# HGRN outputs two slots later, and block 2's input projections in two parts

**Trace summary.** How to read it: one execution, slowest core, us unless ns; L and a number is a source line. 1 busy time by engine, 2 the same in 40 slices (tenths; PEclk the granted TensorE clock), 3 DMA queues, 4 the chain that set the end, 5 groups by cost and what they waited for, 6 DMA issues and landing times.

```text
span 3015.0 us, 30760 instructions
## 1 busy us (share of the span) xinstructions
PE 2850.2 (95%) x12544; PEld 2119.9 (70%) x12544; DVE 1434.4 (48%) x2208; ACT 929.5 (31%) x1469; POOL 542.5 (18%) x506
## 2 busy tenths in 40 slices
PE   7999999999999998989999999999898998899998
PEld 4888888866666666856666678888356555488786
DVE  4764445344544455137621355543314876343444
ACT  4212121243433342024411243433111233252433
POOL 0101010023433333000011022320002543021211
PEclk9999999999999999998999999999995779999999
DMA  7454444130111011200122233332121111222221
GB/s 276 161 196 176 173 173 184 49 132 29 42 36 49 32 46 53 84 28 1 57 86 92 87 117 135 149 125 108 39 84 58 51 51 65 98 84 86 99 85 52
DMA packets 42910, 280.97 MB, mean 93 GB/s; under 512 B 4753, under 2 KB 4881, under 8 KB 16529
## 3 DMA queue, kind: packets, MB, share of 16 engines
q1 hardware_dynamic: 40464, 268.52, 24.0%
q10 hardware_dynamic: 2304, 10.49, 0.9%
HBM read 264.31 MB, written 14.68 MB: 93 GB/s over the span
## 4 chain that ended last, share of the span: by engine, by line
PE 82%; DVE 10%; ACT 5%; POOL 2%; issue 1%; DMA 0%; DVEq 0%; SPq 0%; POOLq 0%; ACTq 0%
PE ps L308 81%; POOL tb L2608 1%; DVE wb L2714 1%; POOL x L1317 0%; DVE at L1457 0%; DVE wb L2718 0%; POOL x L1316 0%; DMA x<-in_x 0%; ACT hd L1360 0%; DVE x L1446 0%; ACT hd L1358 0%; ACT x L1375 0%; PE ps L2782 0%; DVE xm L1175 0%; ACT L1368 0%
## 5 line engine op out<-in xcount | busy, mean ns | idle before, releaser
L308 PE MATMUL ps<-xs,wh 128*128 128x512 f32 (+1 forms) x3328 | 946.3, 370 | 16.1 <-DVE xs L888 13.9
L308 PEld LDWEIGHTS ps<-xs,wh 128*128 128x128 f32 x3328 | 603.0, 189 | 125.2 <-issue 22.1
L308 PE MATMUL ps<-xs,wl 128*128 128x512 f32 (+1 forms) x1664 | 612.4, 368 | 0.0
L308 PE MATMUL ps<-h,wh 128*128 128x512 f32 (+1 forms) x1408 | 391.0, 364 | 8.3 <-POOL h L1072 8.3
L864 DVE TENSOR_TENSOR wl<-w,wh 128x2048 fp32r<-128x2048 f32 (+3 forms) x122 | 267.1, 2190 | 247.0 <-ACT wh L858 247.0
L308 PEld LDWEIGHTS ps<-xs,wl 128*128 128x128 f32 x1664 | 314.9, 189 | 52.5
L858 ACT ACTIVATE wh<-w 128x2048 fp32r<-128x2048 f32 (+3 forms) x122 | 220.7, 1809 | 312.3 <-PE ps L308 280.4
L308 PEld LDWEIGHTS ps<-h,wh 128*128 128x128 f32 x1408 | 253.5, 189 | 51.6 <-POOL h L1072 10.0
L308 PE MATMUL ps<-h,wl 128*128 128x512 f32 (+1 forms) x704 | 256.0, 364 | 0.0
L308 PE MATMUL ps<-xp,w 128*128 128x512 f32 x512 | 230.4, 597 | 2.8 <-DMA w<-in_whf 2.8
L1072 POOL TENSOR_TENSOR h<-t,h 128x512 fp32r<-128x512 f32 x66 | 75.7, 1151 | 777.1 <-ACT h L988 777.1
(11 more groups left out here) (384 smaller groups left out, 3899.4 us busy)
## 6 DMA issues: line engine op xcount, KB each, us to landing
w<-in_adat SPq DMA_DIRECT2D x52, 1024.0 KB, 5.0
w<-in_f1i SPq DMA_DIRECT2D x22, 1024.0 KB, 6.4
w<-in_f2i SPq DMA_DIRECT2D x22, 1024.0 KB, 4.8
w<-in_f3i SPq DMA_DIRECT2D x22, 1024.0 KB, 4.8
s_tables<-t ACTq DMA_DIRECT2D x16, 640.0 KB, 3.0
cs<-s_tables SPq DMA_DIRECT2D x16, 640.0 KB, 4.0
w<-in_ada SPq DMA_DIRECT2D x8, 1024.0 KB, 9.3
w<-in_whf SPq DMA_DIRECT2D x8, 1024.0 KB, 4.8
```

The lines of the kernel that those rows point to most:

```text
L308: return e.matmul(out, l, r, start=st, stop=sp)
```

**Timings so far.**

| what | value |
|---|---|
| median of the runs | 3018.04 us |
| profiled execution, its own time / its span | 3016.84 us / 3015.0 us |
| TensorE busy | 2850.2 us, 95% |
| VectorE / ScalarE / GpSimd busy | 48% / 31% / 18% |
| mean granted TensorE clock | 0.956 |
| granted clock, 2240 to 2260 / 2260 to 2300 / 2300 to 2320 us | 0.92 / 0.50 / 0.59 |
| one split of 128x2048, ScalarE / VectorE | 1.8 us / 2.2 us |
| TensorE's waits for the shifted inputs of the compression (L2316) | 6.0 us in 2 |
| `c1k` weights, two transfers of 1,024 KB, issue to landing | 6.3 us (median) |

**Task.**

```python
h = rmsnorm(x, norm1_g[li]) * (1.0 + sc1) + sh1
z = h @ w_in[li]
zq, zkc, zvc, zks, zvs, zkw, zvw, zg, zs = jnp.split(z, cuts, axis=-1)
gates = jax.nn.sigmoid(zg.reshape(b, l, ATTN_HEADS, 3))
...
def compress_blocks(kv, pe, w1, w2):
    ...
    blocks = kv[:, idx] + pe[None, None, :, None, :]
    flat = blocks.transpose(0, 1, 3, 2, 4).reshape(b, n_cmp, KV_HEADS, CMP_BLOCK * HEAD_DIM)
    out = jax.nn.gelu(flat @ w1) @ w2
```

**Change tried.** HGRN's output goes from slots 0 and 1 to 2 and 3 of the next head, and the states two slots later. Block 2's normed input is written as `x2h` and `x2l`; all its projections use split operands, with two pairs of buffers `b2_half`; the first two weights are split at the end of the FFN before. The values' and gates' weights are one matrix of 280 columns, in two tiles. S5's inputs are projected ahead of the compression, the values behind its first layer; `rj` has one buffer for each half.

```diff
@@ hgrn_items
-                out += [("state", h, j, s) for j, s in {1: [(0, 0)], 3: [(0, 1)], 4: [(1, 0)], 5: [(0, 2)], 6: [(1, 1)],
-                                                        8: [(1, 2)]}.get(i, [])]
+                out += [("state", h, j, s) for j, s in {3: [(0, 0)], 5: [(0, 1)], 6: [(1, 0)], 7: [(0, 2)], 8: [(1, 1)],
+                                                        10: [(1, 2)]}.get(i, [])]
...
-                if i < 2 and h:
-                    out.append(("out", h - 1, i))
+                if i in (2, 3) and h:
+                    out.append(("out", h - 1, i - 2))
@@ act_ffn, at its end
+        if F.more.get("tables"):
+            for n in range(12, 16):
+                w.wait_ge(*tbW[n % 4].at(n))
+            for key in B2K[0:2]:
+                split_hi(e, w, key, b2_half)
         act_then(e, w, F, 3)
@@ dve_ffn
+                if F.more.get("tables") and n == len(F.groups) - 1 and q == 3:
+                    for k2_ in B2K[0:2]:
+                        split_lo(e, w, k2_, b2_half)
                 for m in (2 * q, 2 * q + 1):
@@ sp_b2
-        load(e, w, ("w2v", 0, 2048), (vnP, 3))
-        load(e, w, ("w2g", 0, 192), (vnP, 3))
-        for u in range(2):
-            load(e, w, ("w2s", u, 2048), (prP, "s", 2 * u + 1))
+        for key in B2K[3:6]:
+            load(e, w, key, (loV, key))
         for y in range(2):
             for i in range(2):
                 load(e, w, ("c1" + "kv"[y], i, 2048), (cpP, "h", y, 1))
+            if y == 0:
+                for key in B2K[6:]:
+                    load(e, w, key, (loV, key))
@@ act_b2, dve_b2
-        act_shift(e, w, "b2", KT, m2(0), x2, b2V, b2A)
+        act_norm3(e, w, b2_parts, bn)
...
-        dve_norm(e, w, "b2", xv, KT, b1a, f2_tmp[5], x2, b2V)
+        dve_norm3(e, w, b2_parts, bn)
@@ pe_b2, project
-                m = mm(e, b, wv[:, k, 128 * y:128 * y + 128], x2[:, k, :], k == 0, k == KT - 1)
+                m = pe_group3(e, b, wh, wl, slice(128 * y, 128 * y + 128), x2h, x2l, k, k == 0, k == KT - 1)
@@ pe_b2, values
-            for k in range(KT):
-                mm(e, b[:, 0:256], x2[:, k, 128 * i:128 * i + 128], wv[:, k, :], k == 0, k == KT - 1)
-            for k in range(KT):
-                m = mm(e, b[:, 256:280], x2[:, k, 128 * i:128 * i + 128], wgv[:, k, :], k == 0, k == KT - 1)
...
+        def values(i):
...
+                mm(e, b[:, 0:280], x2h[:, k, t], wh[:, k % 4, :], k == 0, False)
+                mm(e, b[:, 0:280], x2h[:, k, t], wl[:, k % 4, :], False, False)
+                m = mm(e, b[:, 0:280], x2l[:, k, t], wh[:, k % 4, :], False, k == KT - 1)
...
+        values(0)
         b = banks.take(w, "kc")
...
+        for i in range(1, 4):
+            values(i)
```

More of the change, by code:

```diff
@@ L194, in lay_out @@
     out["w2k"] = tiles(np.concatenate([seg[3], seg[5]], 1), 256)
-    out["w2v"] = tiles(np.concatenate([seg[4], seg[6]], 1), 256)
-    out["w2g"] = tiles(seg[7], 24)
+    vg = np.concatenate([seg[4], seg[6], seg[7]], 1)
+    out["w2vg"] = np.concatenate([tiles(vg[512 * i:512 * i + 512], 280) for i in range(2)], 0)
     out["w2s"] = tiles(seg[8], 256)
@@ L517, in build @@
     bn = [al("t", 512) for _ in range(3)]
+    x2h = rows(al("x2h", KT * TL, FR), KT)
+    back_to(len(held) - 1)
     XM2 = al("xm", KT * TL)
-    x2 = rows(XM2, KT)
     C2 = al("c2", NCST2 - 512)
@@ L524, in cst2 @@
         return C2[:, o:o + c]
+    x2l = rows(al("x2l", KT * TL, FR), KT)
+    back_to(len(held) - 1)
     mix, us = rows(al("mix", 8 * TL), 8), rows(al("us", 4 * TL), 4)
@@ L534, in build @@
     KC, VC = al("kc", 62), al("vc", 128)
-    rj = XM2[:, 0:16 * 62].rearrange("p (j h n) -> p j h n", j=16, h=2)
     SCc = XM2[:, 1024:1272]
@@ L539, in build @@
     PB = [XM2[:, 2560:3072], XM2[:, 3072:3584], XM2[:, 3584:4096], RP[2]]
+    rj = [al("rj", 1024)[:, 0:16 * 62].rearrange("p (j h n) -> p j h n", j=16, h=2) for _ in range(2)]
+    back_to(len(held) - 2)
     PT = [al("pt", 512) for _ in range(3)] + [RP[3]]
@@ L551, in build @@
     pe = vec("pe").rearrange("p (y j) -> p y j", y=2)
+    al("below", 1700)
+    b2_half = halves_of()
+    back_to(len(held) - 5)
     T5B = [al("cs", 1280) for _ in range(3)]
@@ L2227, in build @@
     nfV, finV = sig("last_norm"), sig("last_norm_sum")
+    B2K = [("w2q", 0, 2048), ("w2q", 1, 2048), ("w2k", 0, 2048), ("w2c", 0, 2048), ("w2s", 0, 2048), ("w2s", 1, 2048),
+           ("w2vg", 0, 1120), ("w2vg", 1, 1120)]
     sil2 = ring(f2_tmp[3:6])
@@ L2263, in build @@
     c2L = sig("c2", 16)
-    b2V, b2A = sig("b2_norm_dve"), sig("b2_norm_act")
+    b2_parts = [("b2", xv, TL, b1a, m2(0), f2_tmp[5], x2h, x2l)]
     prP = sig("b2_proj_pe")
@@ L2271, in sp_b2 @@
     def sp_b2(e, w):
-        for u in range(2):
-            load(e, w, ("w2q", u, 2048), (prP, "q", 2 * u + 1))
-        load(e, w, ("w2k", 0, 2048), (prP, "k", 1))
+        for key in B2K[0:3]:
+            load(e, w, key, (loV, key))
         w.wait_ge(*endN[0].at(*endN[1:]))
         e.dma_start(C2, dr["cst2"][:, 0:NCST2 - 512]).then_inc(*c2L.of("c2"))
-        load(e, w, ("w2c", 0, 2048), (prP, "c", 1))
-        load(e, w, ("w2v", 0, 2048), (vnP, 3))
-        load(e, w, ("w2g", 0, 192), (vnP, 3))
-        for u in range(2):
-            load(e, w, ("w2s", u, 2048), (prP, "s", 2 * u + 1))
+        for key in B2K[3:6]:
+            load(e, w, key, (loV, key))
         for y in range(2):
@@ L2303, in act_proj @@
                          scale=-0.125 if name[0] == "q" else 1.0).then_inc(*rpA.of(r))
+            if r in (1, 3, 5):
+                b2_half.give((B2K[r // 2],), (prP, "qqk"[r // 2], (1, 3, 1)[r // 2]))
+                split_hi(e, w, B2K[r // 2 + 2], b2_half)
+        b2_half.give((B2K[3],), (prP, "c", 1))
+        split_hi(e, w, B2K[5], b2_half)
+        for i in range(2):
+            w.wait_ge(*prP.at("s", i))
+            e.activation(us[:, i, :], banks("pr", "s", i), ACT.Copy).then_inc(*usA.of(i))
+        b2_half.give((B2K[4],), (prP, "s", 1))
+        w.wait_ge(*rpV.at(6, "sum"))
+        w.wait_ge(*cpV.at("v", 1, 1))
+        for y in range(2):
+            for j in range(1, 16, 2):
+                e.activation(rj[y][:, j, :, :], xk[:, y, :, 2 * j:2 * j + 481:16], ACT.Identity,
+                             bias=pe[:, y, j:j + 1]).then_inc(*cpA.of("r", y, j))
+        split_hi(e, w, B2K[6], b2_half)
+        for i in range(2, 4):
+            w.wait_ge(*prP.at("s", i))
+            e.activation(us[:, i, :], banks("pr", "s", i), ACT.Copy).then_inc(*usA.of(i))
+        b2_half.give((B2K[5],), (prP, "s", 3))
+        split_hi(e, w, B2K[7], b2_half)
+        for y in range(2):
+            for m in range(2):
+                w.wait_ge(*cpP.at("h", y, m))
+                e.activation(g1[:, y, m, :], banks("ch", y, m)[:, 0:62], ACT.Gelu_apprx_tanh).then_inc(*cpA.of("g", y, m))
         for i in range(4):
@@ L2345, in dve_proj @@
                                 ALU.add).then_inc(*rpV.of(r, "sum" if n + 1 == len(dsts) else n))
+            if r in (1, 3, 5):
+                split_lo(e, w, B2K[r // 2 + 2], b2_half)
         w.wait_ge(*prP.at("c", 1))
@@ L2351, in dve_proj @@
             e.tensor_copy(xk[64:128, 1, h, 0:511], b[E, 1:512]).then_inc(*cpV.of("v", h, 1))
-        for i in range(4):
+        split_lo(e, w, B2K[5], b2_half)
+        w.wait_ge(*rpV.at(6, "sum"))
+        w.wait_ge(*cpV.at("v", 1, 1))
+        for y in range(2):
+            for j in range(0, 16, 2):
+                e.tensor_scalar(rj[y][:, j, :, :], xk[:, y, :, 2 * j:2 * j + 481:16], pe[:, y, j:j + 1], None,
+                                ALU.add).then_inc(*cpV.of("r", y, j))
+        for key in B2K[6:8]:
+            split_lo(e, w, key, b2_half)
+        def values(i):
             z = vn[:, i, 256:280]
@@ L2383, in pe_b2, with parts @@
     def pe_b2(e, w):
+        def parts(key, nk=KT):
+            hi, lo = b2_half(key)
+            w.wait_ge(*loV.at(key))
+            return rows(hi[:, 0:key[2]], nk), rows(lo[:, 0:key[2]], nk)
         def project(key, y, name, free, ready=False):
-            ap, there = weight(key)
-            wv = rows(ap, KT)
-            w.wait_ge(*there)
+            wh, wl = parts(key)
             b = banks.take(w, "pr", *name)
@@ L2390, in project @@
                 if ready:
-                    w.wait_ge(*b2A.at("b2", k))
-                m = mm(e, b, wv[:, k, 128 * y:128 * y + 128], x2[:, k, :], k == 0, k == KT - 1)
+                    w.wait_ge(*nlV.at("b2", k))
+                m = pe_group3(e, b, wh, wl, slice(128 * y, 128 * y + 128), x2h, x2l, k, k == 0, k == KT - 1)
             m.then_inc(*prP.of(*name))
@@ L2411, in pe_b2 @@
         project(("w2c", 0, 2048), 1, ("c", 1), (cpV, "v", 1, 1))
[L2412 to L2416, removed]
-        for i in range(4):
-            b = banks.take(w, "vn", i)
-            for k in range(KT):
-                mm(e, b[:, 0:256], x2[:, k, 128 * i:128 * i + 128], wv[:, k, :], k == 0, k == KT - 1)
-            for k in range(KT):
```

(20 more changed lines are left out.)

**Predicted.** TensorE is busy for 95% of the span, so time falls only where its work shrinks or an empty stretch closes. HGRN's 24 us and block 2's 4 us sum to 28 us saved: 2990 us, range 2977 to 3003.

**Outcome.** The kernel now needs 1.0% less time.

The changed kernel took 2986.75 us (median of four runs, 2985.38 to 2987.24) against 3017.47 us before: ratio 0.9896, 95% interval 0.9879 to 0.9913. Its profiled execution took 2985.38 us with a span of 2983.5 us, 31.5 us less than the 3015.0 us before. TensorE is busy for 2813.8 us, 36.4 us less.

A forecast was written before the change was run, and what follows sets the result against it.

The forecast's parts named there:

- HGRN: HGRN's heads: seven TensorE waits for the last mask copy, 28.5 us, covered by over 7 us of ready work; 24 us saved.
- end of the FFN (two splits in front): End of the FFN before block 2: two weight splits ahead of the last accumulations delay its end by about 4 us.
- norm and first projection: Block 2's start: the norm needs 16 VectorE steps instead of 8, so the first projection ends about 6 us later.
- the other eleven projections: Block 2: a projection as eight split groups takes 5.4 us against 6.9 us plain; eleven save 16 us.
- values: Block 2's values: 96 records instead of 128 (21.0 us), 22 us expected at the low clock of 0.50; nothing gained.
- compression, its waits and its transfer: Block 2's compression: waits for shifted inputs (6.0 us) go, a new wait of 8 us for second-half weights comes.
- the pace of 0.19 us a record: Pace of the narrow matmuls, applied to the values' 96 records: 18 us, before allowing for the low clock.
- The new wait: Compression: second-half weights reuse the first half's slots, so their loads are issued only when it ends; 8 us.

**Why the prediction was right, and which of its steps were not.**

The forecast was 2990 us and the time 2986.75 us. That it came so near is in part luck, since two errors of opposite sign met in it: HGRN gave 12.2 us less than forecast, all that follows it 15.7 us more. The gain of 31.5 us between the profiled spans (30.7 us between the medians) comes two thirds from block 2 and one third from HGRN, where the forecast had 4 and 24. The largest single cause is that one of block 2's projections, written as split matmuls (three products of high and low parts in place of each plain f32 one), costs TensorE 5.4 us where the plain form costs 6.9 us: with one plain matmul of the high parts put back in place of each three and all else left, the kernel took 3001.88 us, 15.1 us more. With HGRN's old list put back alone it took 2997.37 us, which gives the HGRN part 10.6 us.

| stage | forecast, us | between the traces, us |
|---|---|---|
| HGRN | -24 | -11.8 |
| end of the FFN (two splits in front) | +4 | +4.9 |
| norm and first projection | +6 | +1.0 |
| the other eleven projections | -16 | -15.6 |
| values | 0 | -6.7 |
| compression, its waits and its transfer | +2 | -4.8 |
| between and behind (FFN, attention) | 0 | +1.5 |
| sum | -28 | -31.5 |

HGRN, forecast 24 us: the output block was to lie behind more than 7 us of TensorE work that is ready, so that the waits for the mask copy (28.5 us in seven) would go. Mis-sized by half, for two reasons.

- The work put in front was not all ready. In heads 1 to 6 the output block no longer waits (4.6 us a time before), but a projection ahead of it now waits 2.3 us for an earlier copy of the same line, one that ends just before it starts. By the kernel's code a projection waits only for its weights, its input and its accumulator bank, and a masked product's bank comes free with that copy; so I read it as the bank. No run tested that reading. Even so six heads together became 22.7 us shorter. The waits give 14.0 us of it. The output blocks, which had run at a granted clock of 0.50 to 0.66 behind the longer wait, give another 12.2 us, which the forecast had not counted: 28.3 us for the six before, 16.1 us at 1.00 now. In two of the six heads the projections behind the new wait ran at a lower clock (8.8 us for 16 records, mean 0.81, against 7.1 us), which takes 3.4 us back.
- The last head lost 10.9 us. The states start two slots later there too, but it has no next head whose projections could fill the slots, and the banks of the early mLSTM projections are released by VectorE steps queued behind the states. TensorE's waits there rose from 8.6 to 15.4 us, and its busy time from 59.8 to 63.7 us as the mean clock fell from 0.97 to 0.89. The forecast took head 7 for a head like the others. With the old slots for states and output in the last head alone the kernel took 2976.33 us, 10.4 us less; that the states and not the output are to blame is read from the trace and not tested apart.

The FFN's end, forecast as 4 us later because two weight splits stand in front of the last accumulations: it came 4.9 us later. Right in size; the two splits take 4.49 us on VectorE, ahead of the steps that follow the last matmuls. No run took the splits away.

The first projection, forecast to end 6 us later because the norm's VectorE steps double: it ended 1.0 us later (from the norm's start to its eviction 12.2 us against 11.2 us). The step that failed compared the ends of the two norms. Before, the norm was not what set that end: its steps took 5.4 us, and TensorE, which came out of 8.5 us of idling at a granted clock of 0.50, needed 9.5 us for the matmuls behind them. After, the slower norm hides that low clock, since TensorE keeps up with it.

The other eleven projections, forecast 16 us from 0.43 us a record, two to a plain matmul, against a group of three split ones every 0.68 us: 15.6 us. Right. The Trainium skill, "FP8 and Floating Point Precision", TensorE Precision Notes, has a true FP32 matmul as four passes of high and low products; the trace's times agree with that, 0.86 us for a plain one of 512 columns against 0.68 us for the three products that are written out here.

Values and compression, forecast as no gain and 2 us lost: 6.7 and 4.8 us gained. The step that failed is the pace of 0.19 us a record, taken for the values from the compression's narrow matmuls (64 of 62 columns in 12.09 us). That stretch was mostly at half clock; at full clock the same 64 take 7.26 us, 0.11 us each. And the values' 280 columns take 0.13 us at full clock and 0.23 us at half: 14.2 us for all 96, where 20.9 us had gone before and 22 us were expected. The clock did fall where it was expected to, but came back some 4 us into the values. The compression's own first half, left at 12.09 us in the forecast, gained 4.8 us by the same clock.

The new wait, for the compression's second-half weights whose loads now wait for the first half to end, was forecast at 8 us and measured 7.45 us. What the forecast left out is its second cost, the half clock behind it, at which the compression's second half took 13.88 us, as it had in the kernel before, and not 7.3 us. With the second half's weights loaded ahead of the values' both went, and a smaller wait of 1.58 us came ahead of the values, with about 6 us at half clock behind it: 11.6 us less from the norm to the attention, and 2966.27 us in all. The Trainium skill, "TensorE: Matmul & The Clock Gate", The HAM clock gate, says that the throttled state is the default and activity releases it; the trace agrees in part, with 0.50 after the 7.45 us without work and 1.00 again while the values run, but the 13.88 us of narrow matmuls in between did not release it.

**What to carry to other kernels.**

Before a pace is carried from one stretch to another, read the granted clock of the stretch that it was measured in: a wait costs its own length and, where the clock falls, what TensorE then loses at half clock, and a change that closes it can give both back. Here the clock fell after all six of HGRN's waits of 4.6 us and after two of the six of 2.3 us. A reordering that is covered by the next iteration's work has to be looked at for the last iteration by itself, where that work is missing. When loads are reordered in a ring of slots, write down whose release each load waits for.

**What the runs showed of the hardware.**

- The granted clock stayed at 1.00 over 14 us of back-to-back 62-column f32 matmuls, but 13.88 us of the same matmuls entered at 0.50 did not raise it; it rose some 4 us into the 280-column ones that followed.
- A 62-column f32 matmul record costs 0.11 us at full clock and 0.22 us at half (7.26 and 13.88 us for 64), and its weight load is busy nearly all the time at either level (67 loads in 7.84 of 8.00 us, 81 in 17.40 of 17.40 us): 0.12 us a load against 0.21 us, so the pace of the weight loads falls with the clock too.
- In the kernel with the reordered loads 1.6 us without a matmul, after 14.4 us of narrow ones, were followed by a clock of 0.50 for about 6 us. In HGRN four of six stretches of 2.3 us without a matmul left it at 1.00.
